# Residual before the weight split, splits on GpSimd, moved modulation parts, constant matmuls in the two-map attention

## What was changed

Four things change. In units that feed a norm, VectorE does the residual add first and the split of unit i+2 after it. The split of the unit two behind the last unit of a stage half is made by GpSimd (seven units), and the load of the raw slot waits for that one. Some modulation parts are given to other units. In the two-map attention, TensorE issues matmuls of constants into the bank that the transposes then overwrite: four in each of the first two steps, one in each other step.

```diff
@@ ada_plan
-    for i in (0, 1, 8, 9):
-        n[i] = 2
-    for a, b, by in ((2, 6, 1), (12, 24, 2), (24, 50, 1), (74, 82, 2), (93, 100, 2), (101, 110, 2), (119, 158, 1)):
+    for a, b, by in ((2, 6, 1), (12, 24, 2), (24, 49, 1), (63, 71, 2), (72, 78, 2), (78, 98, 2), (101, 111, 2), (124, 150, 1),
+                     (173, 177, 1)):
         for i in range(a, b, by):
             n[i] = 1
+    for i in (0, 1, 8, 9, 34):
+        n[i] = 2
...
+POOL_SPLIT = [u["i"] + 2 for u in UNITS if fed_norm(u) is not None and chunks_of(u)[-1] == KD - 1 and u["kind"] != "lpart"]
...
@@ sync: loads of raw
+                    elif before == "w" and a in POOL_SPLIT:
+                        sp.wait_ge(*at("raw_split", a))
...
@@ gpsimd: step of unit i
+                    if i + 2 in POOL_SPLIT:
+                        w = i + 2
+                        size = usize(UNITS[w])
+                        pool.wait_ge(*at("hi", w))
+                        pool.tensor_tensor(wslot(wlo, w, size), slot_raw(RAW_AT["w", w], size), wslot(whi, w, size).bitcast(F32),
+                                           ALU.subtract).then_inc(*tick("raw_split", w))
...
@@ vector
-                if i >= NU:
+                if i >= NU or i in POOL_SPLIT:
                     return
...
+            def chunk_soon(u):
+                return fed_norm(u) is not None and u["kind"] != "lpart" and (u["kind"] != "down" or u["idx"] % KD > 0)
...
-                    if (u["kind"], u["idx"]) != ("lpart", 0):
+                    soon = chunk_soon(u)
+                    if (u["kind"], u["idx"]) != ("lpart", 0) and not soon:
                         split_lo(i + 2)
                     if u["kind"] in ("up", "down") and UNITS[i - 1]["kind"] == "up":
                         ffn_lo(UNITS[i - 1])
                     evac(u)
+                    if soon:
+                        split_lo(i + 2)
...
@@ tensor
+            def split_done(i):
+                return at("raw_split", i) if i in POOL_SPLIT else at("raw_used", RAW_AT["w", i])
...
+            def keep_busy(dst, m):
+                for _ in range(4 if m < 2 else 1):
+                    pe.matmul(dst[:, 0:256], ones, cst[:, 0:256], start=True, stop=True)
...
@@ attn, step m (k is "c" in the two-map attention)
+                        if k == "c":
+                            dst = take(("T", st, m, 0))
+                            keep_busy(dst, m)
                         pe.wait_ge(*at("cmb" if k == "c" else "p", (st, m)))
...
-                            dst = take(key)
+                            if k != "c":
+                                dst = take(key)
```

More of the change, by code:

```diff
@@ L329, in noted @@
         return self.known.get((name, key), 0)
-SEMAPHORES = ["small", "x_in", "hi", "lo", "raw_used", "unit", "pm_act", "pm_dve", "aux", "aux_act", "aux_dve",
+SEMAPHORES = ["small", "x_in", "hi", "lo", "raw_used", "raw_split", "unit", "pm_act", "pm_dve", "aux", "aux_act", "aux_dve",
               "silu_c", "mod", "sq", "sumsq", "sd", "rinv", "xr", "hhi", "hlo", "xres",
@@ L1590, in unit @@
                     return
-                pe.wait_ge(*at("raw_used", RAW_AT["w", i]))
+                pe.wait_ge(*split_done(i))
                 pm_free(i)
@@ L1597, in unit @@
                     down_part(u, list(range(kt - 1)))
-                    pe.wait_ge(*at("raw_used", RAW_AT["w", i + 1]))
+                    pe.wait_ge(*split_done(i + 1))
                     pm_free(i + 1)
```

## What the kernel has to compute

```python
# first block, two layers: x and ctx of 256 tokens each, D = 1024
h = modulate(rms_norm(x, norm1_g[i]), sh1, sc1)            # modulation: silu(c) @ w_ada + b_ada
a_z, bq, bk, bv, cq, ck, cv = split_proj(h @ w_in[i])
...
def diff_attn_block(q, k, v, lam):                         # the two-map attention
    s = jnp.einsum('bqhmd,bkhmd->bhmqk', q, k).astype(jnp.float32) * q.shape[-1] ** -0.5
    p = jax.nn.softmax(s, axis=-1)
    pd = p[:, :, 0] - lam * p[:, :, 1]
    return jnp.einsum('bhqk,bkhd->bqhd', pd.astype(v.dtype), v)
...
x = x + g1 * (jnp.concatenate([out_a, out_b, out_c], axis=-1) @ w_out[i])
x = x + g2 * conv_ffn(modulate(rms_norm(x, norm2_g[i]), sh2, sc2),
                      w_up[i], conv_w[i], conv_b[i], w_down[i])
# layer 0 does the same for ctx
# second block on x: h += gate * recurrent_mixer(...); h += gate * sqrelu_mlp(...);
# shared keys and values; h += gate * chunk_attention(...); h += gate * sqrelu_mlp(...)
```

## The kernel as it stood

| what | value |
|---|---|
| median of three runs | 1857.04 us (1854.72 to 1859.99) |
| the profiled execution | 1859.22 us, span 1857.4 us |
| mean granted TensorE clock | 0.938 |
| TensorE matmul busy | 1715.1 us (92%) |
| VectorE busy | 1318.6 us (71%) |
| ScalarE busy | 825.9 us (44%) |
| GpSimd busy | 150.2 us (8%) |
| chain that ended last | TensorE 77%, VectorE 13%, ScalarE 4%, issue 2%, DMA 2%, GpSimd 2% |
| DMA | 317.81 MB, 171 GB/s mean |

### Profiler output for the unedited kernel

How to read it: one execution, slowest core, us unless ns; L and a number is a source line. 1 busy time by engine, 2 the same in 40 slices (tenths; PEclk the granted TensorE clock), 3 DMA queues, 4 the chain that set the end, 5 groups by cost and what they waited for, 6 DMA issues and landing times.

```text
span 1857.4 us, 28006 instructions
## 1 busy us (share of the span) xinstructions
PE 1715.1 (92%) x11486; PEld 1523.4 (82%) x11486; DVE 1318.6 (71%) x1849; ACT 825.9 (44%) x1185; POOL 150.2 (8%) x155
## 2 busy tenths in 40 slices
PE   5998989899999998889899998957999989889999
PEld 2886677688788876876899997957999979689999
DVE  4676667788888877645577877889888886755453
ACT  3333452543224423535464545483635444436362
POOL 0313000011001100430010000010000000000000
PEclk8998599999999999887999998988999989799999
DMA  9531003243464455310246656636798974124552
GB/s 375 183 133 72 1 1 124 94 165 111 173 244 189 160 202 201 114 69 1 91 145 219 231 178 239 232 118 257 284 350 335 344 272 163 68 91 162 197 169 86
DMA packets 46574, 317.81 MB, mean 171 GB/s; under 512 B 5232, under 2 KB 6256, under 8 KB 12272
## 3 DMA queue, kind: packets, MB, share of 16 engines
q1 hardware_dynamic: 45936, 312.68, 46.5%
q0 software_dynamic: 512, 3.35, 0.5%
HBM read 314.96 MB, written 1.05 MB: 170 GB/s over the span
## 4 chain that ended last, share of the span: by engine, by line
PE 77%; DVE 13%; ACT 4%; issue 2%; DMA 2%; POOL 2%; POOLq 0%; DVEq 0%; SPq 0%; ACTq 0%
PE PM L1497 20%; PE PM L1499 20%; PE PM L1498 20%; PE PO L1765 4%; PE PM L1729 4%; DVE wlo L938 3%; PE PX L1749 2%; DVE acc L967 2%; ACT whi L651 1%; PE PO L1683 1%; PE PX L1662 1%; DVE Hlo L1408 1%; PE PM L1571 1%; DVE T L1398 1%; PE PM L1572 1%
## 5 line engine op out<-in xcount | busy, mean ns | idle before, releaser
L1497 PE MATMUL PM<-Hhi,whi 128*128 128x256 f32 (+1 forms) x1686 | 527.6, 313 | 22.8 <-DVE Hlo L1343 17.4
L938 DVE TENSOR_TENSOR wlo<-raw,whi 128x2048 fp32r<-128x2048 f32 (+3 forms) x204 | 444.4, 2178 | 136.1 <-ACT whi L651 135.6
L1499 PE MATMUL PM<-Hhi,wlo 128*128 128x256 f32 (+1 forms) x1686 | 522.3, 310 | 0.0
L1498 PE MATMUL PM<-Hlo,whi 128*128 128x256 f32 (+1 forms) x1686 | 522.3, 310 | 0.0
L651 ACT ACTIVATE whi<-raw 128x2048 fp32r<-128x2048 f32 (+3 forms) x204 | 365.2, 1790 | 135.5 <-PE PM L1499 83.5
L1497 PEld LDWEIGHTS PM<-Hhi,whi 128*128 128x128 f32 x1686 | 322.8, 191 | 52.0 <-issue 28.2
L1498 PEld LDWEIGHTS PM<-Hlo,whi 128*128 128x128 f32 x1686 | 323.0, 192 | 16.3 <-issue 0.2
L1499 PEld LDWEIGHTS PM<-Hhi,wlo 128*128 128x128 f32 x1686 | 322.8, 191 | 16.5
L1497 PE MATMUL PM<-Ghi,whi 128*128 128x256 f32 (+1 forms) x864 | 267.6, 310 | 0.8 <-DVE X L1113 0.8
L1499 PE MATMUL PM<-Ghi,wlo 128*128 128x256 f32 (+1 forms) x864 | 263.3, 305 | 0.0
L1498 PE MATMUL PM<-Glo,whi 128*128 128x256 f32 (+1 forms) x864 | 263.2, 305 | 0.0
(11 more groups left out here) (210 smaller groups left out, 2287.9 us busy)
## 6 DMA issues: line engine op xcount, KB each, us to landing
raw<-in_ada SPq DMA_DIRECT2D x104, 1024.0 KB, 5.3
raw<-in_wm SPq DMA_DIRECT2D x93, 1024.0 KB, 5.1
raw<-in_wl SPq DMA_DIRECT2D x68, 1024.0 KB, 5.3
raw<-in_wl SPq DMA_DIRECT2D x32, 704.0 KB, 4.1
raw<-in_wm SPq DMA_DIRECT2D x5, 768.0 KB, 4.5
raw<-in_wm SPq DMA_DIRECT2D x4, 704.0 KB, 4.0
X<-in_x SPq DMA_DIRECT2D x1, 2048.0 KB, 11.9
bias<-in_bias POOLq DMA_DIRECT2D x1, 2048.0 KB, 10.5
```

The lines of the kernel that those rows point to most:

```text
L938: dve.tensor_tensor(wslot(wlo, i, usize(u)), slot_raw(n, usize(u)), wslot(whi, i, usize(u)).bitcast(F32), ALU.subtract)\
L1497: pe.matmul(out, st_hi, mv_hi, start=first, stop=False)
L1498: pe.matmul(out, st_hi, mv_lo, start=False, stop=False)
L1499: return pe.matmul(out, st_lo, mv_hi, start=False, stop=last)
```

## Forecast, written ahead of the run

TensorE was taken to bound most of the span (92% busy). The terms summed as 1857 - 20 - 11 + 2 - 1 = 1827 us, with the likeliest put at 1830 us, range 1812 to 1864.

## Measured

Run time stayed within half a per cent, down by 0.41%.

The changed kernel took 1848.14 us (median of 12 executions, 1843.15 to 1852.76), the kernel before 1854.83 us beside it (12 executions). The ratio is 0.9959 with a 95% interval of 0.9945 to 0.9973: 0.4% faster, some 7.6 us. Forecast were 1830 us and a range of 1812 to 1864, so the time lies in the range, but the gain is little over a quarter of what was forecast.

The account below looks back on a forecast made before the run.

Parts of the forecast that it names:

- Attention: Two-map attention of L0 and L1: constants hold full clock and fill first waits, softmax then sets steps; 20 us won.
- Parts in L1: Modulation parts moved among the up and down units of L1, where VectorE has some idle time; 2 us lost.
- Parts taken away: Modulation parts leave three stage ends (about 1 us each), key units (5 us) and near the scan (3 us).
- Splits: Residual before split, and GpSimd's splits fitting behind the norm; 1 us won together.

## Afterwards

### Why the forecast had the direction and missed the size

**The main cause of the outcome.** The constant matmuls let the two-map attention run at full clock (1.00 instead of 0.50), worth about 18 us: the changed kernel without them took 1867.88 us, 0.57% more than the kernel before, with them 0.41% less. The moved parts and the splits, forecast at 10 us won together, took 8 to 11 us of this back: the constants alone made the kernel 0.83% faster (ratio 0.9917), the whole change 0.41%, and the rest without constants 0.57% slower. The largest loss, and the one that the forecast missed most, is in the up and down units of L1, which went from 193.4 to 210.4 us. With the parts put back in their old places that stretch took 190.0 us, with the splits put back instead 215.0 us, so it was the parts. It used up the 15.2 us that moving the parts won at the places they left.

**Attention, forecast at 20 us won: the size was right, two of its steps were not.** The forecast said that full-height work would hold the clock at full, that it would also fill the waits of the first steps, and that softmax would then set a step's time near 3.2 us. The stretch of L0's attention became 12.6 us shorter and that of L1 6.1 us, and a step with 512 keys went from 4.65 to 2.96 us. By total times the constants gave 18 us on top of the other changes and 15 us alone. But the constants fill no wait at the entry: TensorE waited 2.87 us for ScalarE as before, the clock fell to half as before, and the first four constants came behind the wait, in 3.78 us at half clock. It is after them that the clock rose. Nor did softmax set the 2.96 us: with constants in the first two steps only, later steps took 2.57, 2.49 and 3.38 us, the last with a wait of 0.86 us for VectorE. TensorE's waits for VectorE came to 2.8 us in both attentions then, so of the 20 later constants, 8.6 us at 0.43 each, about 5.8 us were still on the path. In "TensorE: Matmul & The Clock Gate", section "What's actually happening", the Trainium skill says that the throttled state is the default and that activity releases it. The traces agree in that the constants at half clock were followed by 1.00, but being busy was not enough: TensorE counted as busy in 10.00 of 10.00 us at 0.50, with constants of 32 rows among its work.

**Parts in L1, forecast at 2 us lost: this step failed.** The forecast took VectorE's idle time in L1 for room. In the stretch VectorE was idle for 46 us of 193.3, and the nine further parts needed 27.6 us; the stretch grew by 17.0 us, 1.9 us for each further part. The idle time was not free: an up unit of L1 is a round in which VectorE's convolution releases ScalarE's silu and split, and that split releases VectorE's own. Its 5.95 us hold one wait of 1.38 us, and a part needs 2.75 us or more, so about 1.4 us of each is added to the round. The rest of the 1.9 us comes behind it: TensorE's sums over finished parts stand in its order and waited 6.6 us for VectorE in three places of L1, and the clock fell once (0.99 over the stretch). Their shares were not taken apart.

**Parts taken away, forecast at 11 us won: mis-sized low.** The stretch from the scan to the first norm of the MLP became 6.7 us shorter and that of the key units with the norm before them 8.5 us, 15.2 in these two alone. With the parts back in place they took 69.2 and 53.2 us against 60.9 and 44.1. Behind them, the last stage, where four parts now sit in the first MLP units, took 2.9 us more; the forecast had no term for it. Taken together the new places won nothing: with the splits as changed the kernel took 0.9951 of the time before without them and 0.9959 with, and with the splits as before 0.9917 without and 0.9943 with, where the intervals (0.9892 to 0.9942, 0.9923 to 0.9962) overlap.

**Splits, forecast at 1 us won: not borne out.** In the out units of L0 VectorE is the bound (busy 27.95 of 29 us). With the residual first, a split stands between the residual and the parts that TensorE's sums wait for, where VectorE had made it in idle time ahead of the residual. This wait was 3.7 us in place of 1.5, the clock fell for a moment (0.89 over 15 us, where it was 1.00), and the stretch took 3.7 us more; with the splits as before it took 70.1 us as it had. The seven GpSimd splits of 4.59 us each delayed nobody: the trace names no instruction that waited for one. VectorE needs 2.29 us for the same split, so the Trainium skill's "GPSIMD Engine Reference", section "Engine selection", which puts two-input elementwise work at about half of VectorE's speed, agrees with the trace. In total the splits cost nothing to 6 us: 0.9959 against 0.9943 with the new places, 0.9951 against 0.9917 with the old. The intervals of the first pair overlap widely, and those of the second (0.9930 to 0.9972, 0.9892 to 0.9942) a little, so only the loss in L0's out units is shown.

**The sum.** Forecast were 20 + 11 + 1 us won and 2 lost, 30 us. The stretches show 18.7 won in the attentions and 15.2 at the scan and the key units, and 17.0 lost in L1, 3.7 in the out units of L0 and 2.9 in the last stage: 10.3 us won. The spans of the two profiled executions differ by 11.0; the other stretches moved by at most 2.6 us each, and against each other. **What stayed open:** whether fewer parts in L1, say one in four units, would leave the gain at the key units was not tried.

### What to carry to other kernels

Idle time inside a round between two engines is room only up to the length of the one wait in that round, so look at the timeline of one unit, not at the busy share of a stage, before work is put there. Where TensorE is on the chain at half clock though busy, look at what height of the array its matmuls use; eight full-height matmuls behind the wait at the entry of each attention were enough here (21 us, 1.1%), though TensorE spent 3.78 us at half clock on the first four in L0. One more in each later step cost about 6 us again by the two medians (1842.5 against 1836.8 us), whose ratios' intervals (0.9892 to 0.9942, 0.9858 to 0.9915) overlap a little. An operation put ahead of another in an engine's order also delays the third party that waits for the second.

### What the runs showed of the hardware that was not expected

- The granted clock does not follow TensorE's busy share. With constants of 32 rows TensorE was busy throughout at 0.50 for 71.7 us, and the kernel took 1888.2 us; with the same matmuls on 128 rows the clock was 1.00 and the kernel took 1842.5 us.
- Once up, the clock held through some 40 us of two-map attention (0.96 from 180 to 185 us, 1.00 from 185 to 220 us; constants in the first two steps only) in which the scores use 32 rows and TensorE was idle for 13% of the time in one stretch of 10 us. The same steps entered at half clock stay at half, as in the kernel before from 175 to 210 us. What the steps' work keeps and what it can lift are thus two things.
